# Hybrid encoder trunk on one core: the output projection as three split products, ScalarE for normalising and v, and an earlier split of the first expert's w1

### What is the reference?

```python
x = layer_norm(x, ln_in_g, ln_in_b)
proj = x @ w_in + b_in                      # 1024 -> 1792
a, gt, q, k, v = split(proj)                # 512, 512, 512 (8 heads), 128, 128 (2 kv heads)
u = causal_depthwise_conv(a * sigmoid(gt), w_dw)       # width 31
conv_out = silu(layer_norm(u, ln_conv_g, ln_conv_b))
attn_out = swa_gqa_sinks(q, k, v, sinks)               # chunks of 64, window 128
mix = concatenate([conv_out, attn_out]) @ w_out + b_out      # 1024 -> 1024
x = layer_norm(ALPHA * x + mix, ln_mix_g, ln_mix_b)
ffn = hier_moe(x, ...)     # 1 of 4 groups, 2 of its 8 experts: (silu(xb @ w1[e]) * (xb @ w3[e])) @ w2[e]
x = layer_norm(ALPHA * x + ffn, ln_ffn_g, ln_ffn_b)
```

### Which lines change?

- `out_half` does 24 fp32r matmuls instead of 8 float32 ones. The high parts of the conv and attention results are copied by ScalarE (`mix_high`, `mixa_high`), the rests are subtracted by VectorE (`mix_low`, `mixa_low`). The order of the halves is changed.
- w_out is split in two column halves in the first period (ScalarE `wout_high`, GpSimd `wout_rest`). One half stays; the other is written to HBM and read back in each period into the ring, whose loads for the next chunk start after the seventh half of this one.
- The scaling and shift of `ln1` move from VectorE to ScalarE for chunks 1 to 3 (`ln1_norm`; GpSimd makes the bias). v's bias and evictions move to ScalarE, with a second set of PE transposes. Sigmoid writes into `u`.
- The runs of conv taps are cut at other places: 60 taps of the next chunk are done in a period ahead instead of 74, and 70 instead of 82 ahead of the last period.
- The first expert's weights are loaded after the seventh half of the last chunk; w1's split is done ahead of the routing's end, both on ScalarE and VectorE.

```diff
-        STAGE = 26488
+        STAGE = 29496
...
+        NWO = KD // 2
+        wo = [twin(f"wo{p}", arena_at, wout_at + p * 2 * D, 4, 512) for p in range(NWO)]
+        wo_raw = [arena[:, wout_at + (2 * p + 1) * D:wout_at + (2 * p + 2) * D].rearrange("p (k n) -> p k n", k=2)
+                  for p in range(NWO)]
+        wo_d = nc.dram_tensor("wo_d", (NWO, P, 2 * D), F32).ap()
+        ringw = [twin(f"ringw{i}", arena_at, i * 2 * D, 4, 512) for i in range(NRING)]
...
+        OUT_MID = ((0, 0), (1, 0), (0, 1), (1, 1), (2, 1), (2, 0), (3, 1), (3, 0))
+        OUT_LAST = ((0, 0), (0, 1), (1, 0), (1, 1), (2, 0), (2, 1), (3, 1), (3, 0))
+        RING_LAST = 7
...
             def load_tile(c, n):
 
-                last = n - NRING if n >= NRING else n + (NW - 1 - n) // NRING * NRING
-                wait_used(sp, c if n >= NRING else c - 1, last)
+                if n >= NRING:
+                    wait_used(sp, c, n - NRING)
+                elif c == 1:
+                    wait_used(sp, 0, n + (NW - 1 - n) // NRING * NRING)
                 sp.dma_start(f32(ring[n % NRING][:, :, :].rearrange("p k n -> p (k n)")), wi_d[n])\
                   .then_inc(ring_in[n % NRING], 16)
 
...
+            def load_wout(n):
+
+                cols_n = slice(n * 512, (n + 1) * 512)
+                for p in range(NWO):
+                    if 2 * p < CT:
+                        sp.dma_start(wo_raw[p], w_out[0][2 * p * P:(2 * p + 2) * P, cols_n]
+                                     .rearrange("(k p) n -> p k n", p=P)).then_inc(S["ld_wout"], 16)
+                    else:
+                        for kv in range(NKV):
+                            r0 = CONV + kv * GQ * HD + (2 * p - CT) * HD
+                            sp.dma_start(wo_raw[p][kv * HD:(kv + 1) * HD, :, :], w_out[0][r0:r0 + 2 * HD, cols_n]
+                                         .rearrange("(g d) n -> d g n", d=HD)).then_inc(S["ld_wout"], 16)
+
+            def store_wout():
+                for p in range(NWO):
+                    sp.wait_ge(S["wo_lo"], p + 1)
+                    sp.dma_start(wo_d[p], f32(wo[p][:, :, :].rearrange("p k n -> p (k n)"))).then_inc(S["wo_out"], 16)
+
+            def load_wout_ring(c):
+
+                for p in range(NWO):
+                    wait_used(sp, c + 1, NW - NRING + p)
+                    sp.dma_start(f32(ringw[ring_of(p)][:, :, :].rearrange("p k n -> p (k n)")), wo_d[p])\
+                      .then_inc(ring_in[ring_of(p)], 16)
...
-                    store_x2(c - 1, 0)
+                store_x2(c - 1, 0)
                 store_res(c + 1, 2)
-                if c:
-                    load_res(c - 1, 3)
-                    store_x2(c - 1, 1)
+                load_res(c - 1, 3)
+                store_x2(c - 1, 1)
                 store_res(c + 1, 3)
                 if c + 2 < NCH:
                     load_x(c + 2, 0)
                     load_x(c + 2, 1)
-                if c:
-                    store_x2(c - 1, 2)
-                    store_x2(c - 1, 3)
+                sp.wait_ge(S["o_done"], 8 * (c - 1) + RING_LAST)
+                load_tile(c + 1, 0)
+                load_tile(c + 1, 1)
+                store_x2(c - 1, 2)
+                load_tile(c + 1, 2)
+                load_tile(c + 1, 3)
+                store_x2(c - 1, 3)
...
+                    sp.wait_ge(S["v_done"], NCH)
+                    sp.wait_ge(S["o_done"], 8 * c + RING_LAST)
+                    load_w1(0, 0, 0)
+                    load_w3(0, 0, 0)
+                    load_w2(0, 0, 0)
             sp.wait_ge(S["o_done"], 8 * NCH)
...
+                if c == 0:
+                    rstd("ln1_var", "ln1_rs", n, 0)
+                else:
+                    pool.wait_ge(S["ln1_done"], n)
+                    rstd("ln1_var", "ln1_pw", n, 0)
+                    pool.wait_ge(S["ln1_pw"], n - TT + 1)
+                    pool.tensor_scalar(ln1_nb[:, 0:1], mv[:, 0, 0:1], rs[:, 0:1], -1.0, ALU.mult, ALU.mult)\
+                        .then_inc(S["ln1_rs"], 1)
...
+            def wout_rest(n):
+                for p in range(NWO):
+                    pool.wait_ge(S["wo_hi"], NWO * (1 - n) + p + 1)
+                    pool.tensor_tensor(wo[p][:, 2:4, :], wo_raw[p], f32(wo[p][:, 0:2, :]), ALU.subtract)\
+                        .then_inc(S["wo_lo"], 1)
+
...
             def out_half(c, i):
 
-                j, n = i // 2, i % 2
+                j, n = out_order(c)[i]
+                rows = slice(j * P, (j + 1) * P)
+                dst = PR[i % 4][:, :]
                 for k in range(KD):
-                    mt = mix[c % 2] if k < CT else mixa
-                    m = pe.matmul(PR[i % 4][:, :], mt[:, k % CT, j * P:(j + 1) * P],
-                                  wout[:, k, n * 512:(n + 1) * 512], start=(k == 0), stop=(k == KD - 1))
+                    if n and k % 2 == 0:
+                        r = ring_of(k // 2)
+                        loads = (NW - 1 - r) // NRING + 2
+                        pe.wait_ge(ring_in[r], 16 * loads * (c + 1 if c < NCH - 1 else c))
+                    hi = (mixch if k < CT else mixah)[:, k % CT, rows]
+                    lo = (mixcl[c % 2] if k < CT else mixal)[:, k % CT, rows]
+                    w = wo_part(n, k // 2)
+                    pe.matmul(dst, hi, w[:, k % 2, :], start=(k == 0), stop=False)
+                    pe.matmul(dst, hi, w[:, 2 + k % 2, :], start=False, stop=False)
+                    m = pe.matmul(dst, lo, w[:, k % 2, :], start=False, stop=(k == KD - 1))
                 m.then_inc(S["o_done"], 1)
 
...
-                pe.wait_ge(S["mixc_ready"], 4 * NCH)
+                pe.wait_ge(S["ml_ready"], 2 * NCH)
+                pe.wait_ge(S["ol_ready"], 4 * c + 2)
                 pe.wait_ge(S["o_evac"], 8 * (c - 1) + 5)
                 out_half(c, 0)
...
             def sigmoid(c, ct):
                 act.wait_ge(S["gate_done"], 4 * c + ct + 1)
-                if c or ct >= 2:
-                    act.wait_ge(S["u_ready"], 4 * c + ct - 1)
-                act.activation(sg[:, ct % 2, :], PR[2 * (ct % 2) + 1][:, :], ACT.Sigmoid,
+                if c:
+                    act.wait_ge(S["halo_u"], c)
+                act.activation(u[:, ct, HALO:HALO + T], PR[2 * (ct % 2) + 1][:, :], ACT.Sigmoid,
                                bias=b_ag[:, CT + ct:CT + ct + 1]).then_inc(S["sg_ready"], 1)
...
             def vT_evac(c):
                 act.wait_ge(S["v_done"], c + 1)
-                act.copy(pT[:, :, :], PR[1][:, :].rearrange("p (j n) -> p j n", j=TT)).then_inc(S["vT_ready"], 1)
+                act.activation(pT[:, :, :], PR[1][:, :].rearrange("p (j n) -> p j n", j=TT), ACT.Identity,
+                               bias=b_kv[:, 1:2]).then_inc(S["vT_ready"], 1)
+
+            def v_evac(c):
+                act.wait_ge(S["vtr_done"], c + 1)
+                act.copy(vO[:, :, :], PR[2][:, :].rearrange("p (j n) -> p j n", j=TT))
+                act.copy(vE[:, :, :], PR[3][:, :].rearrange("p (j n) -> p j n", j=TT))
+                act.copy(vT_halo, pT[:, TT - 1, AC:P]).then_inc(S["v_ready"], 1)
+
+            def ln1_norm(c, j):
+                n = 4 * c + j
+                t = x_tile(c, j)
+                act.wait_ge(S["ln1_rs"], n + 1)
+                act.activation(t, t, ACT.Identity, bias=ln1_nb[:, 0:1], scale=rs[:, 0:1]).then_inc(S["ln1_done"], 1)
 
...
+            def mix_high(c):
+                if c:
+                    act.wait_ge(S["o_done"], 8 * c)
+                for h in range(2):
+                    act.wait_ge(S["mixc_ready"], 4 * c + 2 * h + 2)
+                    act.copy(mixch[:, 2 * h:2 * h + 2, :], mix[c % 2][:, 2 * h:2 * h + 2, :]).then_inc(S["mh_ready"], 1)
+
+            def mixa_high(c, j):
+                act.wait_ge(S["o_ready"], 8 * c + 2 * j + 2)
+                rows = slice(j * P, (j + 1) * P)
+                act.copy(mixah[:, :, rows], mixa[:, :, rows]).then_inc(S["ah_ready"], 1)
+
+            def wout_high(n):
+                act.wait_ge(S["ld_wout"], 16 * (NWO + 2) * (2 - n))
+                for p in range(NWO):
+                    act.copy(wo[p][:, 0:2, :], wo_raw[p]).then_inc(S["wo_hi"], 1)
+
...
+            act.wait_ge(S["o_done"], 8 * NCH)
+            w13_high(0, 0, 0)
...
                 else:
                     dve.wait_ge(x_in[j % 2], 16 * (2 * c + j // 2 if c else 1))
+                if c:
+                    dve.wait_ge(S["ln1_rs"], n)
                 statistics(t, "ln1_st", 3, n, 0)
                 dve.tensor_scalar(ve[:, 0:1], mv[:, 0, 1:2], EPS, None, ALU.add).then_inc(S["ln1_var"], 1)
+                if c:
+                    return
                 dve.wait_ge(S["ln1_rs"], n + 1)
                 dve.tensor_scalar(t, t, mv[:, 0, 0:1], rs[:, 0:1], ALU.subtract, ALU.mult).then_inc(S["ln1_done"], 1)
 
...
-            def v_evac(c):
-                dve.wait_ge(S["vtr_done"], c + 1)
-                if c:
-                    dve.wait_ge(S["halo_kv"], 2 * c)
```

(146 more changed lines are left out.)

182 lines of the change are left out of this document (103 added, 79 removed).

### What did one profiled run look like?

One profiled execution on the slowest core, in us unless ns is written; L12 is line 12 of the kernel. 1 busy time (PEld: TensorE's weight loads), 2 busy tenths in 40 slices (PEclk: granted clock), 3 DMA queues, 4 the chain that ended last, 5 costly groups with the idle time before them and its releaser, 6 DMA issues.

```text
span 1868.4 us, 22523 instructions
## 1 busy us (share of the span) xinstructions
PE 1634.1 (87%) x7297; PEld 1258.5 (67%) x7298; DVE 1339.2 (72%) x1805; ACT 806.5 (43%) x1410; POOL 360.5 (19%) x329
## 2 busy tenths in 40 slices
PE   3874698999999998897499999999999999999940
PEld 3664586577657864644378888888888877788830
DVE  4898878997899679443789474657364888475937
ACT  5214232323242311221477364546353777365735
POOL 1422002300230000000022122222121321122228
PEclk7995899998999899788599999999999999999975
DMA  8693234233422351203389678858785999669966
GB/s 283 199 313 124 90 119 185 108 124 119 180 91 110 116 214 56 79 23 125 112 291 378 193 251 288 284 175 299 229 291 155 363 379 368 215 221 304 363 194 262
DMA packets 145865, 386.43 MB, mean 207 GB/s; under 512 B 17486, under 2 KB 27887, under 8 KB 138638
## 3 DMA queue, kind: packets, MB, share of 16 engines
q1 hardware_dynamic: 131662, 334.31, 48.9%
q0 software_dynamic: 14144, 51.39, 11.5%
HBM read 312.27 MB, written 73.40 MB: 206 GB/s over the span
## 4 chain that ended last, share of the span: by engine, by line
PE 64%; DVE 20%; issue 5%; DMA 5%; ACT 4%; POOL 3%; SPq 0%; DVEq 0%; ACTq 0%; POOLq 0%
DVE big L1717 11%; PE bank L1170 9%; PE bank L1172 9%; PE bank L1171 9%; PE bank L743 8%; PE bank L813 6%; PE bank L1185 4%; PE bank L1187 4%; PE bank L1186 4%; DMA arena<-in_w_dram 4%; PE bank L1151 2%; PE bank L828 2%; PE bank L834 1%; POOL rf L716 1%; PE bank L843 1%
## 5 line engine op out<-in xcount | busy, mean ns | idle before, releaser
L1717 DVE SCALAR_TENSOR_TENSOR big<-big,cols 128x512 f32<-128x512 f32 x480 | 366.0, 818 | 3.2
L2176 DVE TENSOR_TENSOR rest<-arena,high 128x1024 fp32r<-128x1024 f32 x256 | 300.3, 1220 | 54.7 <-ACT high L1554 54.2
L1170 PE MATMUL bank<-high,xeh 128*128 128x512 f32 x768 | 305.2, 397 | 14.5 <-DVE xel L2168 14.4
L743 PE MATMUL bank<-xTh,ring 128*128 128x512 f32 x896 | 292.2, 402 | 11.7 <-DVE big L1689 7.5
L1172 PE MATMUL bank<-high,xel 128*128 128x512 f32 x768 | 301.0, 392 | 0.0
L1171 PE MATMUL bank<-rest,xeh 128*128 128x512 f32 x768 | 300.5, 391 | 0.0
L1554 ACT CAST high<-arena 128x1024 fp32r<-128x1024 f32 x256 | 253.4, 1053 | 48.5 <-DMA arena<-in_w_dram 32.9
L813 PE MATMUL bank<-arena,big 128*128 128x512 f32 x512 | 230.1, 603 | 1.6 <-ACT big L1322 1.6
L743 PEld LDWEIGHTS bank<-xTh,ring 128*128 128x128 f32 x896 | 172.6, 193 | 54.8 <-DVE big L1689 8.0
L743 PE MATMUL bank<-xTl,ring 128*128 128x512 f32 x448 | 177.4, 396 | 0.0
L1170 PEld LDWEIGHTS bank<-high,xeh 128*128 128x128 f32 x768 | 145.2, 189 | 45.4 <-issue 16.6
(11 more groups left out here) (208 smaller groups left out, 2236.1 us busy)
## 6 DMA issues: line engine op xcount, KB each, us to landing
arena<-in_w_dram SPq DMA_DIRECT2D x96, 2048.0 KB, 14.4
ring<-wi_d SPq DMA_DIRECT2D x42, 1024.0 KB, 4.9
wi_d<-ring SPq DMA_DIRECT2D x14, 1024.0 KB, 7.6
res_d<-big SPq DMA_DIRECT2D x16, 512.0 KB, 3.0
arena<-res_d SPq DMA_DIRECT2D x16, 512.0 KB, 5.6
x_d<-arena SPq DMA_DIRECT2D x16, 512.0 KB, 2.7
sum_d<-arena SPq DMA_DIRECT2D x16, 512.0 KB, 3.6
arena<-sum_d SPq DMA_DIRECT2D x16, 512.0 KB, 10.0
```

The lines of the kernel that those rows point to most:

```text
L743: m = pe.matmul(dst, w[:, a, :], b_[:, k, :], start=(k == 0 and j == 0), stop=(k == KD - 1 and j == 2))
L1170: pe.matmul(dst[:, :], xeh[:, k, :], wh13[s][w][:, k, :], start=(k == 0), stop=False)
L1717: m = dve.scalar_tensor_tensor(mix[c % 2][:, ct, :], u[:, ct, k:k + T], w, mix[c % 2][:, ct, :], ALU.mult, ALU.add)
L2176: dve.tensor_tensor(wl[s][w][:, k2, :], we[s][w][:, k2, :], f32(wh13[s][w][:, k2, :]), ALU.subtract)\
```

### What were the times without the change?

| | before |
|---|---|
| median of 3 runs | 1871.09 us (1870.65 to 1872.15) |
| the profiled execution: its own time | 1870.14 us |
| the profiled execution: its span | 1868.4 us |
| mean granted TensorE clock | 0.921 |
| PE busy | 1634.1 us (87%) |
| DVE busy | 1339.2 us (72%) |
| ACT busy | 806.5 us (43%) |
| POOL busy | 360.5 us (19%) |
| chain that ended last | PE 64%, DVE 20%, issue 5%, DMA 5%, ACT 4%, POOL 3% |
| DVE line L1717 (conv taps) | 480 x 818 ns, 366.0 us busy |
| PE line L813 (`out_half`) | 512 records, 230.1 us busy |
| PE line L743 (`project`) | 896 + 448 records, 292.2 + 177.4 us busy |

### Faster or slower?

The edit cost 1.7% of the run time.

The changed kernel took 1903.34 us (median; 1902.22 to 1904.98) against 1870.87 us of the kernel before on the same chip: a ratio of 1.0174, 95% interval 1.0156 to 1.0192. It is 32 us slower, where 25 us faster was forecast.

What follows compares the result with a forecast made beforehand. The prediction took TensorE to set the pace in the middle periods, VectorE close behind. Middle periods 15, first period's taps 5, last period 3 and experts' start 2 summed to 25 us less, so 1846 us; range 1828 to 1866.

Steps and rivals of the forecast that it cites:

- a split half is 1.26 us shorter than a float32 one: Output projection, middle periods: a half costs 6.87 us in float32, 5.61 us as 24 split matmuls, 1.26 us less.
- I count 15 us: Two middle periods: sixteen halves give 20 us; with VectorE over 90% busy of a shorter period, 15 us are counted.
- 14 taps fewer there free some waits: End of first period, VectorE behind: 14 taps of 0.76 us fewer free waits of TensorE in the next, 5 us.
- 3 us shorter was forecast: Last period: net gain of 3 us.
- 13 us for the halves behind: Last period: the ten halves behind the start of the conv mean gain 13 us.
- 3 for the split: Last period: the conv result's split adds about 3 us before the last chunk's first half.
- the 9 us of taps: Last period: 12 more taps on VectorE before the conv mean, 9 us, eat the gain of the first halves.
- the routing, forecast 2 us: Experts' start: four of VectorE's eight rests before xel move into a gap; 2 us of 4.6 come back.
- The experts stayed as they were: Experts: bound by TensorE, they were to stay unchanged.
- The way to the other side that was named: Strongest way to a slower kernel: about 1880 us; slower by over 0.2% was given 0.09.
- Its first part: Ring loads after the seventh half, w_out's split, store and reload in one queue: TensorE waits some 10 us a period.
- Its second part: VectorE, without slack, delays each score; no size of its own was given.

### Why was the prediction wrong?

**The main cause.** The change took 36 us of work from TensorE, but it delayed work of other engines that TensorE waits for, and these waits cost more than the shorter halves gave. There were three delays. Two sigmoids, written in place, waited at the head of ScalarE's queue for the last conv tap and kept an eviction behind them from TensorE. Twelve to fourteen conv taps a period had moved to where TensorE waits for them. And GpSimd's subtractions for w_out held up VectorE in the first period. With the conv taps cut as before the change, and the two sigmoids moved behind the eviction, the kernel took 1870.0 us, not 1903.3. With fills in place of the w_out subtractions as well, which leaves the rests of w_out out of the result, it took 1852.2 us, where the kernel before took 1872.5 (ratio 0.9905, 0.9883 to 0.9927).

**Nearly right: a split half is 1.26 us shorter than a float32 one.** It took 5.7 us, where a float32 half took 6.87, so 1.1 to 1.2 us less. Up to the first gate of the middle periods the changed kernel was 10 and 7 us ahead of the other.

**Wrong: "I count 15 us" for the two middle periods.** They became 8.5 and 10.4 us longer. The forecast weighed VectorE's sum of work, which hardly changed (1339.2 and 1337.8 us busy), and set a percentage on it. It did not follow the order of the queues. Two things were in the diff and not in the sum. First, sigmoid had lost its own buffer and had to wait for the last conv tap, at the head of ScalarE's queue, and the eviction behind it held up TensorE's router for 14.6 us in each middle period. With the sigmoids moved behind that eviction alone the kernel took 1883.6 us. Second, 14 taps had been moved from the end of one period, where VectorE now sat idle for 9.8 us waiting for scores, to the part of the next one where the conv mean depends on them. With the taps cut as before alone it took 1879.8 us. The two shorten the same wait, so together they give 33 us and not 43. With the taps and the sigmoids put back and fills for the subtractions the middle periods took 182.6 and 186.0 us against 190.2 and 190.7 before the change: 12 us less, so the shorter halves were worth most of the 15 us where nothing else was late.

**Wrong: "14 taps fewer there free some waits", 5 us.** The forecast counted these taps as a gain, because VectorE was behind at the end of the first period. The wait that they were to free was one of 4.9 us, at 322 us. It did go, but the changed kernel waits 6.4 us at 351 us, at later transposes of the same kind, for rows that ScalarE normalises; and what the taps cost came 100 us later. Moving them back made the kernel 23.5 us faster.

**Left out: the first period.** No term of the sum stood for a loss there. It ended 20 us later than before. GpSimd's eight subtractions, 2.4 to 2.85 us each, ran beside eight VectorE instructions with two inputs in SBUF, and each of these took about as long as the subtraction: a conv tap 2.9 us in place of 0.7. With fills in their place the period ended at 306.1 us and not at 320.8, and the kernel took 1889.9 us. Some 5 us of that period are not explained: with ScalarE normalising the first rows ahead of v's evictions the kernel gained 1.9 us.

**The last period: 3 us shorter was forecast and 3.1 measured, in part by luck.** The terms do not add up to 3: 13 us for the halves behind, less 3 for the split, less the 9 us of taps, are 1 us if the halves ahead of the conv mean gain nothing, and 8 to 9 us if their 7.6 us count. Measured, the conv mean came 4.9 us later in the period, not 9, and the wait for the split conv result was 6.5 us, where 1.6 us had been waited for silu before; the halves behind gained the rest. Inside it stood a loss that the forecast did not name. Eighteen taps in a row stood ahead of a softmax, so ScalarE's exponential came late, and an eviction behind it kept TensorE's router waiting for 9.0 us:

```profile
752.64 12.01 DVE L1891 SCALAR_TENSOR_TENSOR big<-big,cols 128x512 f32<-128x512 f32 x18
...
766.35 0.37 ACT L1419 ACTIVATE big<-bank,negm 128x128 f32<-128x128 f32 x1 [12.90 <-DVE negm L1914]
...
769.89 3.63 PE L939 MATMUL bank<-wr,arena 128*128 128x36 f32 x16 [9.01 <-ACT arena L1365]
```

With the taps cut as before, twelve at that place, the period took 171.3 us in place of 182.7.

**Right: the routing, forecast 2 us, measured 2.8 us** (58.9 against 61.7 us), since four of w1's rests ran in the gap ahead of the gather: TensorE's wait for xel at the first expert fell from 4.1 to 1.5 us. The experts stayed as they were (941.1 against 939.3 us).

**The way to the other side that was named was only in part the one that came.** Its first part was a wait of TensorE for weight tiles of the ring, 10 us a period. No such wait is among the large ones of the trace; the delays came from other engines' queues. Its second part, VectorE delaying the scores, is what the last period shows with its 9.0 us.

**What the lower clock adds.** The granted clock of the middle periods fell from 0.96 and 0.95 to 0.90 and 0.89. Around the router's wait of 14.6 us the rows of the changed kernel, and then that of the conv mean in the kernel before, are (PEclk is the granted clock; 0.50 is TensorE's lower level, 1.2 GHz, and 1.00 the upper, 2.4 GHz; 0.57 and 0.64 are means over both):

```profile
core 0: us, PE busy (x) PEld busy (x) DVE busy (x) ACT busy (x) POOL busy (x), PEclk, DMA share, GB/s
421.00:435.40 14.40, 0.00 (x0) 0.00 (x0) 12.34 (x20) 3.48 (x5) 0.00 (x0) 0.57 0.20 72
435.40:439.30 3.90, 3.63 (x16) 3.49 (x16) 0.00 (x0) 0.18 (x2) 0.00 (x0) 0.50 0.00 0
439.30:445.10 5.80, 5.71 (x10) 2.51 (x11) 0.00 (x0) 0.04 (x1) 0.00 (x0) 0.64 0.00 0
```

```profile
413.30:417.00 3.70, 3.67 (x10) 1.71 (x11) 3.59 (x6) 0.00 (x0) 0.00 (x0) 1.00 0.98 414
```

Behind the wait the router took 3.6 us, where it took 2.0 us before, and the conv mean 5.7 us, where it took 3.7 us. So an idle TensorE is paid for once more in the work behind it, here with some 3.7 us in a middle period.

### What carries over to other kernels?

When a change takes away a buffer, ask what the first writer of the shared one now waits for, and then what stands behind that writer in its in-order queue: the wait is paid by whoever needs the next instruction, not by the one that waits. When work is moved from one period to another, compare where each engine sits idle at both places and who waits for the last piece, not the sums of busy time. An elementwise job that is given to GpSimd beside a VectorE that sets the pace has to be priced in VectorE's time too: here one VectorE instruction with two SBUF inputs was held for each GpSimd instruction, however short it was itself.

### What did the runs show of the hardware?

A VectorE instruction with two inputs in SBUF that meets a GpSimd subtraction takes about as long as the subtraction, at both sizes seen here. A tap of 128x512 took 2.9 us in place of 0.74, a multiplication of 128x512 took 2.93 us in place of 0.69, and two softmax steps of only 128x4 took 1.99 and 2.33 us in place of 0.16. The subtractions of 128x1024 themselves took 2.4 us, and up to 2.85 us where one followed on a held instruction of 128x512. The rows of the second four:

```profile
270.39 9.83 POOL L715 TENSOR_TENSOR wo<-arena,wo 128x1024 fp32r<-128x1024 f32 x4 [22.08 <-ACT wo L1466]
270.84 1.99 DVE L1910 SCALAR_TENSOR_TENSOR mm_<-mx,sink_b 128x4 f32<-128x4 f32 x1
272.86 2.33 DVE L1913 TENSOR_TENSOR sk<-sink_b,mm_ 128x4 f32<-128x4 f32 x1
...
275.18 6.19 DVE L1970 TENSOR_TENSOR big<-big 128x512 f32<-128x512 f32 x3
```

Beside a GpSimd fill of the same output a tap kept its 0.67 us and these steps their 0.16 us. The Trainium skill states the rule on the page "SBUF — State Buffer", section "SBUF: two separate sides": GpSimd and VectorE's second port pair are one, held by one of them for a whole instruction, and a VectorE op with two SBUF inputs comes into it only against a GpSimd op that reads SBUF. By that rule the subtractions block the taps and the fills do not, and the trace agrees.

The kernel with the taps and the sigmoids put back spread over 13 us in ten runs, where the changed kernel spread over 3 us in four. The cause was not looked for.
